# MLP weight sums moved from GpSimd to VectorE for every unit but the first

## The edit

POOL keeps the sums of unit 0 and the sums of squares. For units 1 to 31, VectorE makes the four sums itself: S1, S3 and S2 of the next unit after step 2 of each unit's seven, S4 of the next unit after step 6. The waits of the old place move along; the clearing of `ss` on POOL gets two waits of its own.

```diff
@@ POOL, sum_weights
                     if part == 0:
                         pool.wait_ge(wq_in[n % 2], 32 * (NP // 2 * seg + n // 2 + 1))
-                        if n:
-                            pool.wait_ge(wop_split, products(seg, n - 1, "S2"))
...
                 for n in range(NP):
-                    if n:
-                        sum_weights(n, 0)
-                    sum_weights(n, 1)
+                    if n == 0:
+                        sum_weights(0, 1)
                     if seg == 0 and n > NP - 4:
                         if n == NP - 3:
+                            pool.wait_ge(prod, products(0, NU, "A11"))
+                            pool.wait_ge(ss_added, 18)
                             clear()
                         last_squares(n - 1)
@@ VectorE, segment
+                def sum_weights(n, part):
+
+                    summed = 4 * (NP * seg + n)
+                    if part == 0:
+                        dve.wait_ge(wq_in[n % 2], 32 * (NP // 2 * seg + n // 2 + 1))
+                        dve.wait_ge(wop_split, products(seg, n - 1, "S2"))
+                        dve.wait_ge(wq_summed, summed)
+                        add(w_full(n, "S1"), quarter(n, 1, 0), quarter(n, 1, 1)).then_inc(wq_summed, 1)
+                        dve.wait_ge(wq_summed, summed + 1)
+                        minus(w_full(n, "S3"), quarter(n, 0, 0), quarter(n, 1, 0)).then_inc(wq_summed, 1)
+                        minus(w_full(n, "S2"), w_full(n, "S1"), quarter(n, 0, 0)).then_inc(wq_summed, 1)
+                    else:
+                        dve.wait_ge(wop_split, products(seg, n, "A12"))
+                        dve.wait_ge(wq_summed, summed + 3)
+                        minus(w_full(n, "S4"), quarter(n, 0, 1), w_full(n, "S2")).then_inc(wq_summed, 1)
...
                     for place in ops_at(k):
                         op_of_weights(place)
+                    if k % 7 in (2, NB - 2) and k // 7 + 1 < NP:
+                        sum_weights(k // 7 + 1, 0 if k % 7 == 2 else 1)
                     if k == 6:
                         factors()
```

## The program it belongs to

```python
def sq_relu_mlp(h, w_up, w_down):          # w_up 1024 x 4096, w_down 4096 x 1024
    u = jax.nn.relu(h @ w_up)
    return (u * u) @ w_down

def reference(x, ...):
    k_sh = None
    for l in range(DEPTH):                 # DEPTH = 2
        h = rms_norm(x, attn_norm_g[l])
        if l < N_A:                        # layer 0: differential attention
            x = x + diff_attention(h, ...)
        else:                              # layer 1: sliding window, shared k and v
            x = x + swa_sink_attention(h, ..., k_sh, v_sh)
        x = x + sq_relu_mlp(rms_norm(x, mlp_norm_g[l]), mlp_w_up[l], mlp_w_down[l])
        if l == N_A - 1:
            k_sh, v_sh = shared_kv(x, kv_norm_g, w_kv, kv_k_norm_g)
    return x
```

## The kernel as it stood

| what | before |
| --- | --- |
| time, median of 3 | 2216.98 us (2211.59 to 2219.35) |
| profiled execution | 2218.26 us, span 2216.5 us |
| TensorE busy | 2145.7 us (97%) |
| VectorE busy | 1559.2 us (70%) |
| ScalarE busy | 1134.8 us (51%) |
| POOL busy | 759.4 us (34%) |
| granted TensorE clock, mean | 0.992 |

### Its profile

How to read it: one execution, slowest core, us unless ns; L and a number is a source line. 1 busy time by engine, 2 the same in 40 slices (tenths; PEclk the granted TensorE clock), 3 DMA queues, 4 the chain that set the end, 5 groups by cost and what they waited for, 6 DMA issues and landing times.

```text
span 2216.5 us, 34718 instructions
## 1 busy us (share of the span) xinstructions
PE 2145.7 (97%) x11580; PEld 1841.8 (83%) x11580; DVE 1559.2 (70%) x2998; ACT 1134.8 (51%) x2429; POOL 759.4 (34%) x1212
## 2 busy tenths in 40 slices
PE   7999999988999999999999999999999999999999
PEld 6999999977888888787787899987788888778777
DVE  6788888877586666777767647775766666876673
ACT  5566666655455545623434446664455555443342
POOL 2333333331642222233225235434532222322321
PEclk9999999989999999999999999999999999999999
DMA  6111110003424444653543211105244445654252
GB/s 199 47 30 30 29 29 22 1 20 103 135 86 157 157 157 157 252 202 134 190 152 134 72 42 46 31 11 171 87 160 149 144 142 212 256 190 148 99 181 85
DMA packets 190917, 257.71 MB, mean 116 GB/s; under 512 B 15137, under 2 KB 139553, under 8 KB 186145
## 3 DMA queue, kind: packets, MB, share of 16 engines
q1 hardware_dynamic: 190752, 255.65, 34.8%
HBM read 174.09 MB, written 79.69 MB: 114 GB/s over the span
## 4 chain that ended last, share of the span: by engine, by line
PE 79%; DVE 9%; issue 5%; ACT 3%; DMA 2%; POOLq 1%; POOL 0%; SPq 0%; DVEq 0%; ACTq 0%
PE score L2160 42%; PE proj L2160 14%; PE trb L2160 14%; PE pv L2160 6%; DVE xop L1537 2%; DMA w_quad<-in_mlp_w_down 2%; DVE w_op L1537 2%; PE trb L2203 1%; ACT p L1108 1%; DVE xT L1857 1%; PE trb L2257 1%; ACT pb L1483 1%; DVE p L1724 0%; ACT xop L1030 0%; PE trb L2569 0%
## 5 line engine op out<-in xcount | busy, mean ns | idle before, releaser
L2160 PE MATMUL score<-xop,w_op 128*128 128x512 f32 x3840 | 890.6, 390 | 20.6 <-DVE xT L1857 11.9
L2160 PEld LDWEIGHTS score<-xop,w_op 128*128 128x128 f32 x3840 | 719.3, 188 | 177.3 <-DVE w_op L1537 23.8
L2160 PE MATMUL trb<-xop,w_op 128*128 128x512 f32 x1536 | 361.4, 390 | 0.0
L891 POOL TENSOR_TENSOR w_quad<-w_quad,w_sum 128x512 f32<-128x512 f32 x64 | 87.7, 1370 | 782.8 <-DVE w_op L1537 782.8
L1030 ACT ACTIVATE w_op<-w_quad 128x512 fp32r<-128x512 f32 (+1 forms) x336 | 215.3, 643 | 251.8 <-PE score L2160 106.4
L2160 PEld LDWEIGHTS trb<-xop,w_op 128*128 128x128 f32 x1536 | 287.8, 188 | 61.5 <-issue 2.0
L1537 DVE TENSOR_TENSOR w_op<-w_quad,w_op 128x512 fp32r<-128x512 f32 (+1 forms) x336 | 292.6, 876 | 39.8 <-ACT w_op L1030 39.8
L1857 DVE TENSOR_TENSOR xT<-score,xT 128x512 f32<-128x512 f32 x160 | 109.8, 686 | 141.8 <-PE score L2160 136.1
L1537 DVE TENSOR_TENSOR xop<-xop 128x1024 fp32r<-128x1024 f32 x112 | 147.3, 1332 | 9.6 <-ACT xop L1030 9.6
L1030 ACT ACTIVATE quad<-score 128x512 f32<-128x512 f32 x96 | 57.2, 596 | 176.1 <-PE score L2160 173.8
L2160 PE MATMUL proj<-wa_hi,a_hi 128*128 128x384 f32 x418 | 142.6, 341 | 0.8 <-DVE v_parts L1538 0.8
(11 more groups left out here) (316 smaller groups left out, 4288.6 us busy)
## 6 DMA issues: line engine op xcount, KB each, us to landing
xop<-u_dram SPq DMA_DIRECT2D x112, 512.0 KB, 5.3
u_dram<-quad SPq DMA_DIRECT2D x32, 1536.0 KB, 9.7
w_quad<-in_mlp_w_up SPq DMA_DIRECT2D x64, 512.0 KB, 5.5
w_quad<-in_mlp_w_down SPq DMA_DIRECT2D x64, 512.0 KB, 4.8
wa_raw<-in_a_w_qkv SPq DMA_DIRECT2D x96, 128.0 KB, 2.4
quad<-xT_dram SPq DMA_DIRECT2D x32, 256.0 KB, 3.8
xT_dram<-xs SPq DMA_DIRECT2D x32, 256.0 KB, 2.4
u_dram<-quad SPq DMA_DIRECT2D x32, 256.0 KB, 3.8
```

Source lines behind the costliest of these rows:

```text
L891: return pool.tensor_tensor(out, x, y, ALU.subtract)
L2160: return nc.tensor.matmul(out, a, b, start=start, stop=stop, **kw)
```

## On the chip

New time over old: 1.0044, so close to no change.

The change made the kernel slower: 2225.13 us median (2222.39 to 2230.13) against 2216.53 us of the kernel before in the same rounds, a ratio of 1.0044 with a 95% interval of 1.0032 to 1.0056. The profiled span grew from 2216.5 to 2228.2 us; the profiled execution of the kernel after, 2230.13 us, is the slowest of its six, so that what is read from it is more than the 8.6 us between the medians.

A forecast was written before the change was run, and what follows sets the result against it. Both MLPs were taken as bound by TensorE. VectorE's queue would grow 5 to 16 us over eight slice changes, partly hidden by TensorE's lead; 3 us was taken, giving 2220 us, range 2207 to 2236.

The forecast's parts named there:

- no change: Whole kernel: time within 0.3% of the kernel before; chance 0.41, against 0.24 for faster and 0.35 for slower.
- the up half has slack and nothing moves there: Up half of both MLPs: VectorE goes from 172.94 to 211.6 us of 270 and TensorE loses nothing.
- POOL's sums had stretched VectorE's operations: VectorE's low parts run longer beside POOL's sums, 855 against 682 ns; moving the sums gives back 0.8 us per unit.
- VectorE's queue grows at eight slice changes: Down halves, four slice changes per MLP: 0.7 to about 2 us more queue at each, 5 to 16 us in all.
- The sum of 3 us: Whole kernel: net loss taken from the 5 to 16 us, part of it hidden by TensorE's lead of four products.
- The 2.1 us per slice change: At a slice change: two low parts shorten without POOL's sums, 2.19 to 1.21 us and 1.79 to 0.68 us.
- it ends faster if the long operations are POOL's doing: Whole kernel: faster than before if POOL causes all the long VectorE operations; chance of faster 0.24.
- The slower case of 2239 us: Eight slice changes: nothing comes back and no lead is left, 8 x 2.76 = 22 us; chance of slower 0.35.

## Afterwards

### Why the prediction was right and where it was wrong

The forecast was 2220 us, within 2207 to 2236, with "no change" the likeliest; the time was 2225.13 us, slower by 0.44%. The range held it, the favoured case did not. That the range held was in part luck: the prediction reasoned from a small loss at each of eight slice changes, and the loss came at two of them, and in part by ways that it did not have.

The main cause of the measured outcome: the sums of a few units of each MLP, 15 and 16 above all, stand in VectorE's order at the change from the up to the down half, and hold up TensorE there, through ScalarE and directly. The stretch of units 15 to 17 took 13.1 us more in the two MLPs together. With only units 15 to 18 given back to POOL it took 0.5 us more than before, and the kernel 2214.73 us, 0.2% less than before in the same rounds. With 16 to 18 given back, 5.8 us stayed lost, and with 16 alone given back 8.2 us, so 17 and 18 hold some 2.4 us.

Two ways of holding up were found. The sums of unit 15 come ahead of the operations that release a weight load and a store of u, which were issued 1.93 us later; the reloaded tiles behind them landed 3.0 us later, and ScalarE, in order, stood before them with the copy that TensorE needed behind. With unit 15 alone moved the stretch took 5.6 us more. The sums of unit 16 stand where VectorE works without a gap, and TensorE waits for an addition behind them. With all units moved VectorE reached it 5.6 us later, 3.0 us for the late tile and 2.76 us for the four sums; with unit 16 alone moved it came 3.9 us later and the stretch took 4.0 us more. Moving three of the four sums of each unit two steps later in VectorE's order cured the late tile, but then ScalarE waited 5.65 us for the first sum of unit 16 with TensorE's copy behind: the stretch still took 12.6 us more, and the kernel 2231.25 us.

Part of the loss is TensorE's clock. After the pause of 1.82 us in the second MLP of the kernel after, the clock granted (the third number from the end) fell towards the lower of its two levels, 1.2 of 2.4 GHz, and 36 matmuls took 10.06 us for some 8.3:

```profile
1888.00:1890.00 2.00, 2.00 (x6) 1.54 (x5) 1.97 (x4) 0.37 (x1) 0.00 (x0) 0.52 1.05 405
1890.00:1892.00 2.00, 2.00 (x7) 1.62 (x6) 1.91 (x4) 2.00 (x3) 0.00 (x0) 0.62 0.59 218
```

It fell again at the pause of 2.55 us there and at one of 3.05 us in the first MLP, where 24 matmuls took 7.03 and 7.30 us for 5.7. Together that is 1.7, 1.3 and 1.6 us, 4.6 of the 13.1. In the kernel before, pauses of 2.31 and 2.53 us in the same stretches left the clock at 1.00. With unit 16 alone moved most of the 4.0 us was this: the pauses grew by only 0.7 us, and 60 matmuls took 15.6 us for 13.76 in each MLP.

- That the up half has slack and nothing moves there: right but for its last unit. The periods of units 2 to 14 stayed at 19.04 us each, with VectorE busy for 196.74 us of 270; the period of unit 15 went from 19.04 to 21.61 and 22.76 us.
- That POOL's sums had stretched VectorE's operations: right, and larger than forecast. I took 0.8 us back per unit on average; 62 units of four sums at 0.69 us are 171 us, VectorE's busy time rose by 87.5, and (171 - 87.5) / 62 = 1.35 us came back. The low part from `w_quad` went from 855 to 684 ns. The comparison with the low part from `w_sum` was one of time, not of tile: that one ran while POOL was idle.
- That VectorE's queue grows at eight slice changes by 0.7 to 2 us each, 5 to 16 us before the lead hides some: this is the step that failed. The sum of 3 us came from spreading the cost over eight like places. Six cost nothing: the rest of the two MLPs ran 0.8 us shorter. The two where the halves meet cost 5.93 and 7.17 us. The 2.1 us per slice change that were to come back were read at one of the six; where the halves meet nothing came back before TensorE's wait, since no operation of VectorE there had been stretched, and the 2.76 us of unit 16 counted in full. To this came what the sum had no term for: what stood behind the sums of unit 15 (a load, a store, ScalarE's copies), and the clock.
- That it ends faster if the long operations are POOL's doing: they were, and it still ended slower. Only with units 15 to 18 of each MLP left on POOL did the gain show.
- The slower case of 2239 us, 2.76 us at each of eight places, lay outside the stated range of 2207 to 2236.

VectorE's lengthening is seen directly in the kernel before, at one moment at which POOL sums; POOL's lines and VectorE's from one timeline:

```profile
1915.59 1.63 POOL L891 TENSOR_TENSOR w_quad<-w_quad 128x512 f32<-128x512 f32 x1
1915.98 0.68 DVE L1857 TENSOR_TENSOR xT<-trb,xT 128x512 f32<-128x512 f32 x1
1916.59 0.68 DVE L1857 TENSOR_TENSOR xT<-score,xT 128x512 f32<-128x512 f32 x1
1917.16 1.30 POOL L891 TENSOR_TENSOR w_sum<-w_sum,w_quad 128x512 f32<-128x512 f32 x1
1917.35 3.05 DVE L1860 TENSOR_TENSOR quad<-quad 128x512 f32<-128x512 f32 x3
```

The additions that read `trb` or `score`, in PSUM, keep their 0.68 us beside a sum of POOL; three operations with both operands in SBUF take 3.05 us beside one, for 2.08 us after the change. The Trainium skill's page "SBUF — State Buffer", section "SBUF: two separate sides", says that VectorE and GpSimd share one pair of ports, locked for a whole instruction, and that a VectorE operation with two SBUF inputs needs it against a GpSimd operation that reads SBUF. The trace agrees: 0.97 us more in the one case and nothing in the other.

### What to carry to other kernels

Before moving work into another engine's order, list for each place what stands behind it: buffers released to loads and stores, and the operations of a third engine that wait in order. Where there was slack, in the steady stretches, 2.76 us more of VectorE's work per unit cost nothing here; at the seam between the halves the same 2.76 us, moved for one unit alone, cost 1.9 to 3.5 us of TensorE's time in each MLP. Try the move with the units at the seam left out: here that turned a loss of 0.4% into a gain of 0.2%.

### What the runs showed of the hardware

In the eight profiles, TensorE's clock fell at each pause of TensorE of 3.05, 3.69, 4.06, 4.09 and 4.10 us in these stretches. Of the shorter ones of over 1.8 us in the MLPs it fell at those of 1.82, 2.07, 2.45, 2.46, 2.50, 2.51, 2.55 and 2.65 us, and not at 1.90, 1.93, 2.05, 2.27, 2.31, 2.47, 2.50, 2.52, 2.53, 2.54 and 2.64 us. The length of the one pause doesn't settle it. The fall can cost as much as the pause: 1.82 us of waiting and 1.7 us of slower matmuls.

A VectorE operation with both operands in SBUF took longer beside a sum on POOL (three took 3.05 us for 2.08), and one that reads an operand in PSUM did not (0.68 us either way). Over the kernel the 248 sums on POOL had cost VectorE 83.5 us, the 171 us of those sums on VectorE less the 87.5 by which its busy time rose.
